# A reordered front and head schedule of an attention layer, 22 warm products instead of 9, and the sine product of the key rotation on GpSimd

## What was changed

The front warms TensorE with 22 products instead of 9, projects the value tile 1 ahead of the sums of squares, and swaps the keys of head 0 on ScalarE ahead of the logarithms; banks are dealt anew. In the head steps less stands before T and more between M and D; all swaps of head h+1 follow the evacuation of the scores of head h, where three stood earlier, behind D. The weighting of head h-1 moves on VectorE into the softmax of head h, behind the shift, and the splits of the weights move ahead of the fold of the exponentials. The sine product of each key rotation runs on GpSimd.

```diff
...
 WK_FIRST = X_SPLIT * P
-PE_WARM = 9
+PE_WARM = 22
 ROWS_POOL = 13
...
-        def k_step(h, before, after):
-            return before + ["T", ("k", h, range(0, 2)), "M", ("k", h, range(2, KT)), "D"] + after
+        def k_step(h, before, between, after):
+            return before + ["T", ("k", h, range(0, 1)), "M", ("k", h, range(1, KT))] + between + ["D"] + after
...
         STEPS = [
-            k_step(2, [("v", 0, 3, range(0, 5))], [("v", 0, 3, range(5, KT))]),
-            k_step(3, [("v", 0, 4, ALL)], [("v", 0, 5, ALL)]),
-            k_step(4, [("v", 0, 6, ALL)], [("v", 0, 7, ALL)]),
-            k_step(5, [("av", 0), ("av", 1)], [("av", 2)]),
-            k_step(6, [("v", 1, 0, ALL)], [("v", 1, 1, ALL)]),
-            k_step(7, [("v", 1, 2, ALL)], [("v", 1, 3, range(0, 2))]),
-            [("v", 1, 3, range(2, KT)), "T", ("av", 3), "M", ("v", 1, 4, ALL), ("v", 1, 5, range(0, 4)), "D",
-             ("v", 1, 5, range(4, KT))],
-            [("v", 1, 6, ALL), "T", ("v", 1, 7, range(0, 2)), "M", ("v", 1, 7, range(2, KT)), ("ss", 0), ("ss", 1),
-             ("av", 4), "D", ("av", 5), ("av", 6), ("ss", 2), ("wo", 0, range(0, 4)), ("wo", 1, range(0, 4)),
-             ("av", 7), ("wo", 0, range(4, 6)), ("wo", 1, range(4, 6)), ("wo", 2, range(0, 6)), ("ss", 3),
-             ("wo", 3, range(0, 6))] + [("wo", m, range(6, KT)) for m in range(4)],
+            k_step(2, [("v", 0, 3, range(0, 5))], [("v", 0, 3, range(5, KT)), ("v", 0, 4, range(0, 3))],
+                   [("v", 0, 4, range(3, KT))]),
+            k_step(3, [("v", 0, 5, range(0, 5))], [("v", 0, 5, range(5, KT)), ("v", 0, 6, range(0, 3))],
+                   [("v", 0, 6, range(3, KT))]),
+            k_step(4, [("v", 0, 7, range(0, 5))], [("v", 0, 7, range(5, KT))], []),
+            k_step(5, [("av", 0), ("av", 1)], [("av", 2)], []),
+            k_step(6, [("v", 1, 0, range(0, 4))], [("v", 1, 0, range(4, KT))], [("v", 1, 1, ALL)]),
+            k_step(7, [("v", 1, 2, range(0, 5))], [("v", 1, 2, range(5, KT)), ("v", 1, 3, range(0, 3))], []),
+            [("v", 1, 3, range(3, KT)), "T", ("v", 1, 4, range(0, 2)), "M", ("v", 1, 4, range(2, KT)), ("v", 1, 5, ALL),
+             ("av", 3), "D"],
+            [("v", 1, 6, range(0, 5)), "T", ("v", 1, 6, range(5, 7)), "M", ("v", 1, 6, range(7, KT)), ("v", 1, 7, ALL),
+             ("ss", 0), ("ss", 1), ("av", 4), ("av", 5), "D", ("av", 6), ("ss", 2), ("wo", 0, range(0, 4)),
+             ("wo", 1, range(0, 4)), ("wo", 2, range(0, 4)), ("wo", 0, range(4, 6)), ("av", 7),
+             ("wo", 1, range(4, 6)), ("wo", 2, range(4, 6)), ("wo", 3, range(0, 6)), ("ss", 3)]
+            + [("wo", m, range(6, KT)) for m in range(4)],
         ]
-        SWAP_EARLY = (3, 4, 5)
-        AV_BANK = (2, 3, 2, 2, 0, 1, 2, 3)
+        AV_BANK = (2, 3, 2, 0, 1, 0, 2, 3)
...
-            return bank((4, 7)[t] if b == 0 and t < 2 else 2 + t % 2)
+            return bank((4, 5)[t] if b == 0 and t < 2 else 2 + t % 2)
...
+        Q_BANK = (6, 7, 4)
+
         def q_ps(h):
-            return bank(4 + h // 3)[:, h % 3 * W:(h % 3 + 1) * W]
+            return bank(Q_BANK[h // 3])[:, h % 3 * W:(h % 3 + 1) * W]
...
                 if kts[0] == 0:
-                    if n == 1:
-                        pe.wait_ge(ln_done, 1)
-                    elif n in (2, 3):
+                    if n in (2, 3):
                         pe.wait_ge(k_swapped, 1)
...
                     pe.wait_ge(q_made, 3)
+                    pe.wait_ge(v_evac, 2)
                 pe.wait_ge(k_made, h + 1)
...
                         wait(pe, coef_made, 2 * h - 1)
-                        pe.wait_ge(v_evac, 2)
                     elif i == 2:
...
                         pe.wait_ge(av_evac, g + 1)
-                if h == 3:
-                    pe.wait_ge(v_evac, TT + 3)
+                if h in (3, 4):
+                    pe.wait_ge(k_swapped, HEADS)
                 for t in range(TT):
...
             project_v(0, 0, ALL)
-
+            project_v(0, 1, ALL)
...
             ins.then_inc(sums_done, 1)
+            pe.wait_ge(k_swapped, 1)
             for t in range(TT):
-                ins = pe.matmul(bank(5)[:, 3 * W + 2 * t:3 * W + 2 * t + 2], acc_all[:, t * P:(t + 1) * P],
+                ins = pe.matmul(bank(2)[:, 2 * t:2 * t + 2], acc_all[:, t * P:(t + 1) * P],
                                 ones[:, 0:2], start=True, stop=True)
...
-            project_v(0, 1, ALL)
             pe.wait_ge(xgo_made, KT)
-            pe.wait_ge(v_evac, 1)
-            pe.wait_ge(ln_done, 2)
+            pe.wait_ge(ln_done, 1)
             for h in range(HEADS):
+                if h == 6:
+                    pe.wait_ge(v_evac, 1)
                 for i, (h0, _) in enumerate(Q_GROUPS):
...
                 ins.then_inc(q_proj, 1)
+            pe.wait_ge(ln_done, 2)
             for t in range(2, V_FIRST):
...
                 act.activation(Xr[:, kt, :], Xr[:, kt, :], ACT.Square).then_inc(sq_made, 1)
+
+            def swap_k(h):
+
+                b = 2 if h == 0 else 0
+                src = PS[:, b * HALF:(b + 2) * HALF]
+                act.wait_ge(k_proj, h + 1)
+                wait(act, k_made, h)
+                act.activation(rot[0][:, :], src, ACT.Copy).then_inc(k_copied, 1)
+                for q in range(4):
+                    o, i = slice(32 * q, 32 * q + 32), slice(32 * (q ^ 1), 32 * (q ^ 1) + 32)
+                    ins = act.activation(rot[1][o, :], src[i, :], ACT.Copy)
+                ins.then_inc(k_swapped, 1)
...
+            swap_k(0)
             act.wait_ge(sums_done, 1)
...
             act.wait_ge(sums_done, 2)
-            act.activation(rcol[:, :], bank(5)[:, 3 * W:3 * W + 2 * TT], ACT.Ln, bias=epsb[:, 0:1], scale=1.0 / D
+            act.activation(rcol[:, :], bank(2)[:, 0:2 * TT], ACT.Ln, bias=epsb[:, 0:1], scale=1.0 / D
                            ).then_inc(ln_done, 1)
...
-            def swap_k(h):
-
-                b = 2 if h == 0 else 0
-                src = PS[:, b * HALF:(b + 2) * HALF]
-                act.wait_ge(k_proj, h + 1)
-                wait(act, k_made, h)
-                act.activation(rot[0][:, :], src, ACT.Copy).then_inc(k_copied, 1)
-                for q in range(4):
-                    o, i = slice(32 * q, 32 * q + 32), slice(32 * (q ^ 1), 32 * (q ^ 1) + 32)
-                    ins = act.activation(rot[1][o, :], src[i, :], ACT.Copy)
-                ins.then_inc(k_swapped, 1)
-
             def evacuate_values(h):
...
             evacuate_v(0, 0)
-            swap_k(0)
             act.wait_ge(lam_sum, 4)
...
                 evacuate_scores(h)
-                if 0 < h < HEADS - 1 and h + 1 not in SWAP_EARLY:
+                if 0 < h < HEADS - 1:
                     swap_k(h + 1)
...
                         exponential(h)
-                    elif piece == "D" and h + 2 in SWAP_EARLY:
-                        swap_k(h + 2)
                     elif piece[0] == "v" and piece[3][-1] == KT - 1:
...
                 dve.tensor_tensor(rot[0][:, :], rot[0][:, :], cos_r[:, :], ALU.mult).then_inc(k_cos, 1)
-                dve.wait_ge(k_swapped, h + 1)
-                dve.tensor_tensor(rot[1][:, :], rot[1][:, :], sin_r[:, :], ALU.mult).then_inc(k_sin, 1)
                 wait(dve, s_done, 3 * (h - 1))
...
-                src = bank(4 + g, n * W).rearrange("p (h n) -> p h n", h=n)
+                src = bank(Q_BANK[g], n * W).rearrange("p (h n) -> p h n", h=n)
                 a, b = (Kb[1][:, o:o + n * W].rearrange("p (h n) -> p h n", h=n) for o in (0, HALF))
...
                 dve.tensor_tensor(s[:, :, :], s[:, :, :], over_tiles(bank(7, N2)), ALU.subtract).then_inc(shifted, 1)
+                if h:
+                    weigh(h - 1)
                 if 0 < h < HEADS - 1:
                     rotate_k(h + 1)
-                if h == 3:
-                    split_wv(dve, 1, 0)
+                if h + 3 < HEADS:
+                    split_wk(h + 3)
+                if h in (3, 4):
+                    split_wv(dve, 1, h - 3)
                 dve.wait_ge(exp_made, h + 1)
...
                 dve.tensor_scalar(coef[:, W:N2], coef[:, W:N2], lam[:, 4:5], None, ALU.mult).then_inc(coef_made, 1)
+
+            def weigh(h):
+                s = Sc[h % 2]
                 dve.wait_ge(coef_made, 2 * h + 2)
...
                 softmax(h)
-                if h + 3 < HEADS:
-                    split_wk(h + 3)
-                if h == 3:
-                    split_wv(dve, 1, 1)
+            weigh(HEADS - 1)
             normalise(2)
...
         def _(pool):
+            pool.wait_ge(tab, 12)
+            for h in range(HEADS):
+                pool.wait_ge(k_swapped, h + 1)
+                pool.tensor_tensor(rot[1][:, :], rot[1][:, :], sin_r[:, :], ALU.mult).then_inc(k_sin, 1)
...
```

## What the kernel has to compute

```python
q, k, v = jnp.split(h @ w_qkv, 3, axis=-1)          # h = rms_norm(x, g)
q = apply_rotary(q, cos, sin) * (HEAD_DIM ** -0.5)  # 16 half heads of 64
k = apply_rotary(k, cos, sin)
s = jnp.einsum('bqhcd,bkhcd->bhcqk', q_blk, k)
p = jax.nn.softmax(s, axis=-1)
a = p[:, :, 0] - lam * p[:, :, 1]
o = jnp.einsum('bhqk,bkhe->bqhe', a, v)
o = rms_norm(o, subln_g) * (1.0 - lambda_init)
x = x + o.reshape(B, S, N_HEADS * V_DIM) @ w_o
```

## Baseline

| what | value |
|---|---|
| time, median of 2 runs | 590.03 us (589.71 to 590.35) |
| profiled execution, its own time | 590.35 us |
| span of its slowest core | 588.6 us |
| TensorE busy in the span | 560.4 us (95%) |
| VectorE, ScalarE, GpSimd busy | 342.3, 241.5, 52.6 us |
| TensorE's waits up to 270 us, longest: weights of the first key tile | 6.3 us |
| the same: sums of squares (VectorE) | 5.9 us |
| the same: sums of the exponentials | 3.7 us in 5 waits, longest 2.5 us |
| shift, weighting, its difference (VectorE, one each) | 2387, 2393, 1276 ns |
| the cosine product, the sine product, their sum (VectorE, one each) | 1220, 1218, 1226 ns |
| first 2048 KB of the query weights, issue to landing | 11.3 us |

### Profiler output for the unedited kernel

One profiled execution on the slowest core, in us unless ns is written; L12 is line 12 of the kernel. 1 busy time (PEld: TensorE's weight loads), 2 busy tenths in 40 slices (PEclk: granted clock), 3 DMA queues, 4 the chain that ended last, 5 costly groups with the idle time before them and its releaser, 6 DMA issues.

```text
span 588.6 us, 9564 instructions; the slowest of 8 cores (583.1 to 588.6 us)
## 1 busy us (share of the span) xinstructions
PE 560.4 (95%) x3944; PEld 508.3 (86%) x3944; DVE 342.3 (58%) x622; ACT 241.5 (41%) x391; POOL 52.6 (9%) x65
## 2 busy tenths in 40 slices
PE   4978999999989999999999999999999999999996
PEld 4856988778867777779999999999999999999885
DVE  2688785786778859766155555300233245588894
ACT  3865631761753154333343333100200254455491
POOL 0000000000000000000400000011000300045550
PEclk7995999999999999999999999999999999999999
DMA  7968001010410003008999999999999899744470
GB/s 192 313 171 285 3 1 36 1 37 0 168 48 0 1 1 108 1 0 252 331 336 330 339 337 339 341 350 332 329 327 337 287 280 286 241 147 155 153 256 36
DMA packets 19179, 110.17 MB, mean 187 GB/s; under 512 B 2112, under 2 KB 3776, under 8 KB 9920
## 3 DMA queue, kind: packets, MB, share of 16 engines
q1 hardware_dynamic: 19136, 109.56, 57.3%
HBM read 109.03 MB, written 0.52 MB: 186 GB/s over the span
## 4 chain that ended last, share of the span: by engine, by line
PE 78%; DVE 13%; ACT 4%; DMA 2%; issue 1%; SPq 1%; DVEq 0%; ACTq 0%
PE PS L658 35%; PE PS L483 13%; PE PS L637 9%; PE PS L429 4%; PE PS L575 2%; DVE Sc L1123 2%; DMA Xr<-x 2%; PE PS L594 2%; PE PS L534 2%; PE PS L693 2%; PE PS L694 2%; PE PS L695 2%; PE PS L502 2%; DVE Xr L1020 1%; DVE A L1109 1%
## 5 line engine op out<-in xcount | busy, mean ns | idle before, releaser
L658 PE MATMUL PS<-XG,ring 128*128 128x134 f32 (+2 forms) x1792 | 204.6, 276 | 1.2 <-issue 1.1
L658 PEld LDWEIGHTS PS<-XG,ring 128*128 128x128 f32 x1792 | 203.4, 190 | 1.9 <-issue 1.9
L1192 DVE SCALAR_TENSOR_TENSOR T<-raw,par,T 128x132 f32<-128x132 f32 (+1 forms) x176 | 68.9, 438 | 10.4 <-ACT T L917 7.6
L917 ACT ACTIVATE T<-raw,par 128x132 f32<-128x132 f32 (+1 forms) x88 | 41.8, 491 | 48.2 <-DVE raw L1180 48.2
L1180 DVE TENSOR_TENSOR raw<-PS,Rm 128x134 f32<-128x134 f32 (+1 forms) x88 | 24.6, 292 | 57.8 <-PE PS L658 43.2
L637 PE MATMUL PS<-H,ring 128*128 128x132 f32 (+1 forms) x480 | 54.7, 276 | 0.5 <-DVE XO L1161 0.5
L483 PE MATMUL PS<-Wvh,XGh 128*128 128x512 f32 x128 | 53.8, 420 | 1.3 <-DVE Wvl L334 1.0
L637 PEld LDWEIGHTS PS<-H,ring 128*128 128x128 f32 x480 | 54.2, 190 | 0.8 <-issue 0.8
L483 PE MATMUL PS<-Wvh,XGl 128*128 128x512 f32 x128 | 51.0, 399 | 0.0
L483 PE MATMUL PS<-Wvl,XGh 128*128 128x512 f32 x128 | 50.9, 398 | 0.0
L429 PE MATMUL PS<-XGh,Wkh 128*128 128x512 f32 x128 | 44.0, 404 | 6.3 <-ACT Wkh L776 6.3
(11 more groups left out here) (133 smaller groups left out, 765.4 us busy)
## 6 DMA issues: line engine op xcount, KB each, us to landing
ring<-up SPq DMA_DIRECT2D x44, 1024.0 KB, 21.6
ring<-cin SPq DMA_DIRECT2D x8, 1536.0 KB, 34.0
ring<-down SPq DMA_DIRECT2D x8, 1408.0 KB, 26.8
ring<-rows SPq DMA_DIRECT2D x22, 512.0 KB, 4.4
Wvr<-wv SPq DMA_DIRECT2D x4, 1024.0 KB, 13.1
Xr<-x SPq DMA_DIRECT2D x6, 512.0 KB, 14.0
Wkr<-wk SPq DMA_DIRECT2D x6, 512.0 KB, 3.4
ring<-wo SPq DMA_DIRECT2D x2, 1536.0 KB, 8.7
```

Of the source, the lines that this page charges most:

```text
L658: ins = pe.matmul(bank(b)[:, 0:W - 2 * s], ring[u % SLOTS][:, c:c + P], XG[:, kt, own(s)], start=kt == 0, stop=kt == KT - 1)
L917: act.activation(T[p % 2][kind][:, 0:n - 2], raw[p % 2][kind][:, 1:n - 1], ACT.Identity, bias=ffn_col(l, p, kind, 3), scale=ffn_col(l, p, ...
L1192: dve.scalar_tensor_tensor(out=t, in0=raw[p % 2][kind][:, off:off + n - 2], scalar=ffn_col(l, p, kind, c), in1=t, op0=ALU.mult, op1=ALU.ad ...
```

## Measured

New time over old: 1.0286, so slower.

The changed kernel is slower: the ratio to the kernel before is 1.0286 (95% interval 1.0266 to 1.0307), which makes 606 us of 589.4 us, 3 us above the range that was given.

The account below looks back on a forecast made before the run. The prediction took TensorE to bound both stretches, so only its idle and slow-clock time could change. It summed 590 - 3 (front) + 7 (heads) + 1 (slow clock) = 595 us, range 584 to 603.

Parts of the forecast that it names:

- about 2 us in each of five steps for the swap: Heads: from head 3 on, key projections wait for the late swap, covered by 15 value products or fewer; roughly 2 us each.
- 2 to 3 us for the sums of the exponentials and the split value weights: Heads: the moved weighting delays the sum; where value weights are split, fillers do not cover it, costing another 2 to 3 us.
- about 1 us in each of four steps for the reciprocal: Heads: empty fillers after the sum expose about 1 us of the reciprocal in four steps.
- +7 us: Heads: net loss counted for all the new waits, set against the idle time the heads show already.
- The slow clock: Heads: added time of TensorE at a lower clock, +1 to +2 us, as in the stretch from 160 us (0.91).
- 3 us earlier first scores: Front: value tile fills the hole and sums run at full clock; first scores 1 to 5 us earlier, say 3.
- The wait for the query weights: Front: transfers fill the DMA engines until 58 us, so TensorE idles again near 50 us for up to 5 us.
- the rotary tables: Front: with the hole filled and the key copy ahead of the logarithms, the tables come about 3 us earlier.
- GpSimd was rightly left out: Heads: the sine product on GpSimd saves VectorE 1.2 us a head, counted inside the other sums.

## Afterwards

### Why the prediction was wrong

**The main cause.** The changed kernel is 2.9% slower (about 606 us; 595 us was said, with a range of 584 to 603 us), and most of it is one wait: in five of the eight head steps the key projection waits for the swap of the keys before it. The swap is one copy of 1.02 us and four quarter copies of 1.02 us each on ScalarE, it starts only when the scores are evacuated, and it reads the banks that the key projection writes. In four of the five steps the value products that cover it were cut from 24 to 15 or 12; in three, among them the step whose filler of two value heads was left as it was, the swap had stood earlier. The profile shows 9.5 us of these waits in five places, where the kernel before has none. With the swap cut to two copies (the exchange of the key halves left out), and GpSimd's product held back so that it could not get in the way, the time fell by 11.7 us (646.50 to 634.76 us), of an excess of 17.0 us over the kernel before on the same chip. With the former fillers and VectorE's former order, and all swaps late, the time was that of the kernel before (629.11 against 629.48 us). With the whole head schedule undone and the new front and GpSimd's product kept, the ratio to the kernel before was 0.9979 (0.9955 to 1.0002). VectorE's former order alone did not help (ratio 1.0308). The 5.3 us that stay with the short swap belong to the head schedule too; which of its other waits makes how much of them was not tested one by one.

**The waits were foreseen, their sum was not.** The prediction named about 2 us in each of five steps for the swap (9.5 us measured), 2 to 3 us for the sums of the exponentials and the split value weights (waits of 3.3 and 2.4 us) and about 1 us in each of four steps for the reciprocal (3.4 us in four waits). That is 16 to 17 us. Against the idle time which the heads showed already it then counted +7 us, so it took off 9 to 10 us. This step failed. The heads of the kernel before had only 7.3 us of waits on core 3, and the changed kernel kept waits of the same kinds (3.3 us for the sums, 2.4 us for the value weights, 0.9 us for evacuated scores, 6.6 us together). The new waits for the swap and the reciprocal, 12.9 us, came almost wholly on top.

The prediction also put all five waits for the swap down to the early swaps that were given up. In two of these steps, those of the heads 1 and 5, the swap was as late in the kernel before; there the shorter filler alone made the wait.

**The tail was left out.** In the last step's output projection TensorE waits 2.8 us for normalised values, against 0.2 us before. The prediction has no term for it. With the former head schedule and all swaps late the wait was 0.2 us again, so it comes from the head schedule; which part of it was not tested.

**The slow clock was put too low.** The prediction had +1 to +2 us. The stretch from the first scores to the first product of the ConvFFN grew by 18.1 us on core 3 (208.9 to 227.0 us); the new waits in the heads (19.5 - 7.3 = 12.2 us) and in the tail (2.6 us) make 14.8 us, so some 3 us are left for products at the lower clock, estimated only as this remainder. The lower clock shows right behind the first scores (0.72 from 76 to 85 us) and again behind the longest wait for the sums, 2.9 us (0.51 from 180 to 185 us, 0.81 to 190 us); the heads of the kernel before had one such place (0.66 from 170 to 175 us).

**The front had the right size for a wrong reason.** Said were 3 us earlier first scores, and 2.95 us were measured on core 3; that they agree is luck, as the single cores range from 1.6 us later to 4.9 us earlier. The wait for the query weights, put at up to 5 us, was 1.1 us. What ends last is VectorE: the rotary tables come 3.1 us earlier, as said (57.21 against 60.29 us), but the way from there to the last rotated queries takes 18.2 us instead of 16.1 us, and TensorE, which is done with its products by 68.6 us, waits 6.9 us for them. The 2.1 us are GpSimd's: VectorE stands still for 2.33 us until the first sine product is there, where its own took 1.22 us, and one query sum behind the second sine product takes 1.63 us instead of 0.58 us. The idle time has moved, and the lower clock has moved with it from between 40 and 58 us to the first scores.

**GpSimd was rightly left out as the cause of the loss.** With the sine product back on VectorE the kernel was no faster (ratio 1.0325, against 1.0286 for the changed kernel itself on its own chip): the first scores came some 2 us earlier, but the waits for the sums grew to 6.2 us and the heads lost more than that. A product takes 2.40 us on GpSimd where VectorE takes 1.22 us. The Trainium skill, "GPSIMD Engine Reference", section "Key points", calls VectorE about twice as fast for elementwise work; this trace agrees.

### What to carry to other kernels

A filler has to last as long as what it covers: before shortening one, add up what runs on the other engine behind the same event (here 0.6 us of evacuation and 5.1 us of copies) and look for which buffer the next product needs. When new waits are counted against old idle time, check whether the old waits go away; waits on another engine at another place of the step add up. When one cause is removed in a test and the time stays, read the waits again, as the test itself may have moved another instruction into the way.

### What the runs showed of the hardware that was not expected

VectorE and GpSimd stopped each other when all their operands were tiles in SBUF. A fold of two 128x268 halves took 2.48 us instead of 0.44 us while GpSimd's product of 128x1024 ran, in the changed kernel with its key swap cut to two copies. In the front of the changed kernel the first sine product, begun 0.04 us behind VectorE's cosine product, took 3.40 us instead of 2.40 us, and a query sum of VectorE took 1.63 us instead of 0.58 us beside the second one (timeline of VectorE, core 3):

```profile
59.79 1.22 DVE L1069 TENSOR_TENSOR rot<-rot,table 128x1024 f32<-128x1024 f32 x1
...
67.45 0.58 DVE L1089 TENSOR_TENSOR Q<-Kb 128x402 f32<-128x402 f32 x1
...
71.03 1.63 DVE L1089 TENSOR_TENSOR Q<-Kb 128x402 f32<-128x402 f32 x1
```

GpSimd's timeline of the same core:

```profile
59.83 3.40 POOL L1256 TENSOR_TENSOR rot<-rot,table 128x1024 f32<-128x1024 f32 x1 [59.39 <-DVE table L1063]
69.89 2.35 POOL L1256 TENSOR_TENSOR rot<-rot,table 128x1024 f32<-128x1024 f32 x1 [6.65 <-ACT rot L780]
```

The one that began later ended 0.29 us (fold), 2.22 us (sine product) and 0.42 us (query sum) behind the end of the other, which is nearly its own length without company, as if it had waited. VectorE's products with one operand in PSUM were not stopped: four quarter products of the queries took 2.33 us both beside the second sine product and without it, and the shift 2.39 us where it overlapped with another. The Trainium skill, "SBUF — State Buffer", section "Who interferes with whom", says that a VectorE instruction with two SBUF inputs contends with a GpSimd instruction that reads SBUF, that the shared ports are an exclusive lock, and that the order of issue decides who blocks. These durations agree with that.

A copy of 32 partitions took as long on ScalarE as one of 128 (1016 and 1022 ns at the median for 1024 elements out of PSUM), so the swap of four quarters costs four whole copies.
